# Hybrid decoder trunk on one core: VectorE keeps modulation steps back, SyncE loads the bias rows of branches B and C

## The chip, the cores and the metric

One core of a Trainium2 chip runs the whole program. The time is the device time of one execution in microseconds (us). The engines run side by side and meet through semaphores: TensorE (PE, matmuls), VectorE (DVE), ScalarE (ACT), GpSimd (POOL), and SyncE (SP), which here does nothing but issue DMAs. PEclk in a view is the granted clock of TensorE as a share of its full 2.4 GHz; 0.50 is its other level, 1.2 GHz.

## The reference

Two layers over x of 256 tokens by 1024. Each layer has a mixer with three attention branches and then a channel mixer, dense in layer 0 and with 8 experts in layer 1. Both are modulated by vectors made from a conditioning vector c. Cut to what matters here:

```python
for l in range(DEPTH):
    mod = jax.nn.silu(c) @ w_mod[l] + b_mod[l]
    sh1, sc1, g1, sh2, sc2, g2 = jnp.split(mod[:, None, :], 6, axis=-1)
    h = rms_norm(x, norm_mix_g[l]) * (1.0 + sc1) + sh1
    x = x + g1 * hybrid_mixer(h, w_in[l], ..., rel_bias, w_br_a[l], w_br_b[l], w_br_c[l], w_out[l])
    h = rms_norm(x, norm_ffn_g[l]) * (1.0 + sc2) + sh2
    f = swiglu(h, ...) if l % 2 == 0 else moe_swiglu(h, ...)
    x = x + g2 * f
return rms_norm(x, final_norm_g)
```

The product of silu(c) with w_mod (1024 by 6144 in each layer) is the modulation. It is a product with one row, and VectorE does it while TensorE does the rest.

`hybrid_mixer` projects h by w_in, runs differential attention (A, 4 heads), dilated attention (B, 6 heads in 3 groups) and forgetting attention (C, 6 heads), lifts each to 1024 columns, gates and adds them (`merged`) and projects by w_out. A and B add a bias to the scores that depends on the distance of the tokens.

## The kernel before

**Stages.** Start (modulation part 0 of layer 0), mixer of layer 0, dense channel mixer, mixer of layer 1, experts. All weights are float32. A weight is split into a high part and a rest, and each product is three matmuls: high by high, low by high, high by low (L1168 to L1170).

**Units.** In the mixers SP loads everything in units of up to 512 KB (L713, or L716 and L717 for a unit of two pieces) into a ring `raw` of R = 6 slots. A unit is either weights or a modulation step. They are numbered here in the order of loading over the whole kernel: W232 is a unit of weights, M226 a modulation step, and unit k lies in slot k mod 6. Before SP issues the load of unit k it waits until VectorE is done with unit k-6: `low_done` if that was a weight unit, `mod_used` if it was a modulation step. SP's loads go out strictly in this order.

**What becomes of a unit.** Of weights, ScalarE makes `w_hi` (`high`, L932, up to three units ahead of TensorE), VectorE makes `w_lo` as the difference (`use`, L1693), then TensorE multiplies. A modulation step is VectorE's alone: L1703 multiplies the unit by one value of c per partition and adds it to an accumulator `mod`. `mod_sum` later adds up the partitions on TensorE.

**Order.** `mixer_ops` writes one list for each mixer: the projections of the first head pair and of the first values, then 20 tasks (`t`). Each task is one block of one head pair: `scores` (TensorE, then VectorE adds the bias and takes the extreme, L1749, then ScalarE's exp, L978), `weigh` (VectorE, L1756 to L1762), `finish` of the task before, some units of weights, `turn_out`, `turn_probs` (TensorE turns the probabilities, ScalarE copies them to `prob_t`, L986; from task 8 on VectorE copies one half of them, L1771), `norm_out`, the rest of the units, and `values` (L1372). Modulation steps are woven in between these at even spacing, up to some way before the end of the last merge. `Plan` then numbers slots and semaphore counts. VectorE takes the units that stand up to one weight unit ahead of TensorE's place in the list (`ahead`), each engine running through the same list in order.

**Bias rows.** The bias of branch A is loaded at the start. That of B and C (3 transfers of 768 KB and one of 128 KB) is issued from ScalarE's own queue in `bias_of_b_and_c` (L916, L918) in layer 0, just ahead of the exp of task 2; VectorE waits for it (`bias_late`) at task 8.

Of the kernel before, what the change touches and what calls it, by code (L numbers as in the profile page):

```python
# [30 lines left out]
P = 128  # L31
S = 256
# [5 lines left out]
A_HEADS, B_HEADS, C_HEADS, GROUPS = 4, 6, 6, ((128, 1), (512, 4), (2048, 16))  # L38
G = len(GROUPS)
# [10 lines left out]
N_BIAS = 2 * A_HEADS + G * B_HEADS  # L50
# [6 lines left out]
NJ = 384  # L57
# [164 lines left out]
class Plan:  # L222


    def __init__(self, w):
        self.raw_n = self.split_n = self.mod_n = 0
        self.landed = [0] * R
        self.cumsum = 0
        self.owner = [None] * R
        self.segments = {}  # L230
        self.last_misc = {}
        self.units = {}
        self.bank = [0, 0]
        self.turned = self.upper = 0
        self.sums = 0
        self.groups = 0
        self.gain_used = None
        self.qk_ready, self.v_ready = {}, {}
        self.qk_turn = 0
        self.misc = 1  # L240
        self.outs_ready = {}
        self.part_ready = {}
        self.tasks = self.scores = 0
        start = mod_ops(0, 0, w)
        self.segment("start", start[:2] + [("x", None, {})] + start[2:])
        self.segment("mix0", mixer_ops(0, w))

    def unit(self, u):
        u.raw = self.raw_n % R
        self.landed[u.raw] += 16 if u.beside is None else 32  # L250
        u.landed = self.landed[u.raw]
        u.waits = self.owner[u.raw]
        if u.mod is None:
            u.split = self.split_n
            u.hl = self.split_n % H
            self.split_n += 1
            self.owner[u.raw] = ("split", u.split)
        else:
            u.nth = self.mod_n
            self.mod_n += 1  # L260
            self.owner[u.raw] = ("mod", u.nth)
        self.raw_n += 1
# [92 lines left out]
def trunk(nc, x_in, c, norm_mix_g, norm_ffn_g, w_mod, b_mod, w_in, b_forget, lam_q1, lam_k1, lam_q2, lam_k2,  # L355
# [24 lines left out]
    with ExitStack() as ctx:  # L380
# [15 lines left out]
        mod = place("mod", [P, 3, 2 * D])  # L396
# [37 lines left out]
        bias = place("bias", [P, N_BIAS + 1, S])  # L434
# [65 lines left out]
        scratch = nc.dram_tensor("bias_rows", [N_BIAS + 1, NJ], F32, kind="Internal").ap()  # L500
# [13 lines left out]
        bias_rows = sem("bias_rows")  # L514
        bias_landed = sem("bias_landed")
        bias_late = sem("bias_late")
# [101 lines left out]
        def flat_scores(half):  # L618
            return ps[:, 2 + 2 * half:4 + 2 * half, :].rearrange("p b n -> p (b n)")
# [39 lines left out]
        def tile_done(engine, i, unit, a):  # L659
# [3 lines left out]
            else:  # L663
                engine.wait_ge(units_done, unit.split + 1)

        def unit_view(ring, slot, u):
            n, width = u.shape
            return ring[:, slot, 0:n * width].rearrange("p (k n) -> p k n", k=n)
# [29 lines left out]
        def _(sp):  # L698
            def load_segment(name):
                for kind, u, a, _ in plan.segments[name][1]:  # L700
                    if kind == "x":
                        sp.dma_start(x[:], x_in[0].rearrange("(i p) d -> p i d", p=P)).then_inc(x_landed, 16)
                    elif kind == "gain":
                        if a["used"] is not None:
                            sp.wait_ge(misc_read, a["used"])
                        src = gains[a["src"]]
                        src = src[a["l"]] if a["src"] != "final_norm_g" else src
                        sp.dma_start(gain[:], src.partition_broadcast(P)).then_inc(gain_landed, 16)
                    elif u is not None:
                        if u.waits is not None:  # L710
                            sp.wait_ge(low_done if u.waits[0] == "split" else mod_used, u.waits[1] + 1)
                        if u.beside is None:
                            sp.dma_start(unit_view(raw, u.raw, u), u.src).then_inc(raw_landed[u.raw], 16)  # L713
                        else:
                            view, left = unit_view(raw, u.raw, u), u.src.shape[2]
                            sp.dma_start(view[:, :, 0:left], u.src).then_inc(raw_landed[u.raw], 16)  # L716
                            sp.dma_start(view[:, :, left:], u.beside).then_inc(raw_landed[u.raw], 16)  # L717
# [18 lines left out]
            k = 2 + 6 * DENSE_LOOPS  # L736
# [106 lines left out]
        def _(act):  # L843
# [60 lines left out]
                    act.dma_start(dst, src).then_inc(consts_landed, 16)  # L904
            act.wait_ge(bias_rows, 16)

            def toeplitz(row, count):
                return bass.AP(scratch.tensor, row * NJ, [[1, P], [NJ, count], [1, S]])  # L910

            def bias_of_b_and_c():

                r = 2 * A_HEADS
                for gr in range(G):
                    act.dma_start(bias[:, r + gr:r + G * B_HEADS:G, :], toeplitz(r + gr * B_HEADS, B_HEADS))\  # L916
                        .then_inc(bias_late, 16)
                act.dma_start(bias[:, N_BIAS:N_BIAS + 1, :], toeplitz(N_BIAS, 1)).then_inc(bias_late, 16)  # L918

            def turn_high(k, scale=1.0):  # L920

                for n in range(4):
# [11 lines left out]
            def mixer(l):  # L934
                _, ops = plan.segments[f"mix{l}"]
                for kind, unit, a, ahead in ops:
# [33 lines left out]
                        copy_part(a)  # L970
                    elif kind == "scores":
                        pair, i = tasks[a["t"]]
                        if (l, a["t"]) == (0, 2):
                            bias_of_b_and_c()
                        for half in range(2):
                            act.wait_ge(biased, 2 * a["n"] + half + 1)
                            view = by_map(prob[:, half], maps(pair), i)
# [9 lines left out]
                    elif kind == "turn_out":  # L987
                        _, i = tasks[a["t"]]
# [631 lines left out]
        def _(dve):  # L1620
            V = nc.vector
            STT, TT, TS = V.scalar_tensor_tensor, V.tensor_tensor, V.tensor_scalar
            count = [0]
# [93 lines left out]

            def mixer(l):
                _, ops = plan.segments[f"mix{l}"]
                for kind, unit, a, ahead in ops:  # L1720
                    own_first = kind in ("lift", "out") and a["last"]
                    for u in ahead * (not own_first):
                        use(u)
                    if kind == "forget_turn":
                        dve.wait_ge(forget_mm, l + 1)
                        for i in range(NT):
# [9 lines left out]
                    elif kind == "scores":  # L1736
# [9 lines left out]
                        for half in range(2):  # L1746
                            r = bias_of(pair, half)

                            V.tensor_tensor_reduce(by_map(prob[:, half], n, i), by_map(flat_scores(half), n, i),  # L1749
                                                   bias[:, r:r + n, P * (1 - i):S], -1.0, 3e38, ALU.add, ALU.min,  # L1750
                                                   stat[:, NMAX + half:NMAX + half + 1]).then_inc(biased, 1)
                    elif kind == "weigh":
                        pair, i = tasks[a["t"]]
                        RDEN = RDENS[a["t"] % 2]
# [9 lines left out]
                    elif kind == "turn_probs":  # L1764
                        pair, i = tasks[a["t"]]
                        if pair >= 4:
                            if a["n"]:
                                dve.wait_ge(values_done, a["n"])
                            dve.wait_ge(probs_turned, a["turned"] + 2)
                            width = maps(pair) * (i + 1) * P  # L1770
                            V.tensor_copy(prob_t[:, 1, 0:width], flat_scores(1)[:, 0:width]).then_inc(pt_up, 1)  # L1771
                    elif kind == "finish":

                        pair, i = tasks[a["t"]]
# [56 lines left out]
                            TT(x[:, i, cols], x[:, i, cols], lifted[:], ALU.add).then_inc(x_ready, 1)  # L1831
                            dve.wait_ge(x_ready, 8 * l + 2 * a["n"] + i + 1)
                    for u in ahead * own_first:
                        use(u)

            def dense():
                low = dense_low
# [286 lines left out]
```

## Time and profile before

| what | value |
|---|---|
| time, median of 3 runs | 1982.76 us (1980.11 to 1983.51) |
| the profiled execution | 1982.27 us |
| its span in the trace | 1980.5 us |
| TensorE busy | 1880.3 us |
| VectorE busy | 1545.7 us |
| ScalarE busy | 1238.9 us |
| mixer of layer 0 | 43 to 405 us |
| dense channel mixer | 405 to 598 us |
| mixer of layer 1 | 598 to 960 us |
| experts | 960 us to the end |

All times inside the trace count from the start of the span. The time of an execution is 1.8 us longer than its span. Busy shares are averages over stages with different limits; what counts for the change is which wait of TensorE ends last at a place in the mixers.

### The profile page before, as it was taken

The page shows a single profiled execution, that of the slowest core. Times are in us where ns is not written, and L with a number is a line of the kernel's source. Part 1 is how long each engine was busy: PE and PEld are TensorE (multiplying, and loading weights), DVE is VectorE, ACT ScalarE, POOL GpSimd, SP SyncE. Part 2 cuts the span into 40 slices and gives each one's busy share as a digit, 9 for nine tenths or more (in the row PEclk, how much of TensorE's full clock was granted, in tenths as well). Part 3 has the DMA queues.
Part 4 walks back from the last instruction along what each step waited for, and adds up shares of the span by engine and source line. Part 5 has one row for each costly group of instructions (what it writes and reads, how often), then busy time and mean ns, then how long its engine had stood idle before and what let it go on. Part 6 is the DMA issues. An engine that isn't in the chain of part 4 may idle for free.

```text
span 1980.5 us, 30936 instructions
## 1 busy us (share of the span) xinstructions
PE 1880.3 (95%) x10098; PEld 1601.2 (81%) x10098; DVE 1545.7 (78%) x1993; ACT 1238.9 (63%) x1607; POOL 26.8 (1%) x37
## 2 busy tenths in 40 slices
PE   3999998899998999989799999999999999999996
PEld 3789886799997798867688888888888888888885
DVE  6776677654556865665699998999989999899997
ACT  2454443465545445434588787887878778787784
POOL 2000000000000000000100000000000000000000
PEclk8999998999999999999799999999999999999998
DMA  9985677556665854756299999998999999999992
GB/s 293 295 240 163 200 230 235 161 171 190 190 181 185 228 160 130 230 186 239 92 377 375 322 382 334 375 375 321 383 332 375 374 325 382 329 375 377 326 380 107
DMA packets 327332, 541.09 MB, mean 273 GB/s; under 512 B 20499, under 2 KB 140105, under 8 KB 327257
## 3 DMA queue, kind: packets, MB, share of 16 engines
q1 hardware_dynamic: 318354, 534.85, 78.6%
q10 hardware_dynamic: 8552, 5.15, 0.9%
q8 instruction: 45, 0.74, 0.2%
q0 software_dynamic: 352, 0.12, 0.1%
q14 instruction: 29, 0.24, 0.0%
HBM read 538.96 MB, written 1.09 MB: 273 GB/s over the span
## 4 chain that ended last, share of the span: by engine, by line
PE 86%; DVE 8%; issue 2%; ACT 2%; DMA 1%; SPq 0%; DVEq 0%; ACTq 0%
PE ps L1168 26%; PE ps L1170 25%; PE ps L1169 25%; DVE mod L1703 2%; PE ps L1372 2%; PE ps L1522 2%; DVE w_lo L1693 2%; PE ps L1499 1%; PE ps L1327 1%; DMA raw<-in_w_mod 1%; PE ps L1209 1%; PE ps L1347 1%; ACT prob L978 1%; DVE merged L1817 1%; DVE lifted L1814 1%
## 5 line engine op out<-in xcount | busy, mean ns | idle before, releaser
L1919 DVE TENSOR_TENSOR e_lo<-e_raw,e_hi 128x1024 fp32r<-128x1024 f32 x672 | 786.7, 1220 | 29.0 <-ACT e_hi L1055 12.2
L1055 ACT ACTIVATE e_hi<-e_raw 128x1024 fp32r<-128x1024 f32 x672 | 704.5, 1062 | 160.6 <-PE ps L1170 160.5
L1168 PE MATMUL ps<-e_hi,xg_hi 128*128 128x512 f32 x896 | 355.0, 396 | 1.4 <-issue 1.4
L1170 PE MATMUL ps<-e_hi,xg_lo 128*128 128x512 f32 x896 | 350.0, 391 | 0.0
L1169 PE MATMUL ps<-e_lo,xg_hi 128*128 128x512 f32 x896 | 349.6, 390 | 0.0
L1693 DVE TENSOR_TENSOR w_lo<-raw,w_hi 128x1024 fp32r<-128x1024 f32 x184 | 219.6, 1199 | 94.4 <-ACT w_hi L932 90.5
L1168 PE MATMUL ps<-ht_hi,w_hi 128*128 128x256 f32 x864 | 250.4, 290 | 8.5 <-ACT vals L952 5.7
L1170 PE MATMUL ps<-ht_hi,w_lo 128*128 128x256 f32 x864 | 246.3, 285 | 0.0
L1169 PE MATMUL ps<-ht_lo,w_hi 128*128 128x256 f32 x864 | 246.2, 285 | 0.0
L932 ACT ACTIVATE w_hi<-raw 128x1024 fp32r<-128x1024 f32 x184 | 189.0, 1035 | 77.8 <-PE ps L1170 46.0
L1170 PEld LDWEIGHTS ps<-e_hi,xg_lo 128*128 128x128 f32 x896 | 168.6, 188 | 36.2
L1168 PEld LDWEIGHTS ps<-e_hi,xg_hi 128*128 128x128 f32 x896 | 168.8, 188 | 34.9 <-issue 1.6
L1169 PEld LDWEIGHTS ps<-e_lo,xg_hi 128*128 128x128 f32 x896 | 169.0, 189 | 33.5
L1168 PEld LDWEIGHTS ps<-ht_hi,w_hi 128*128 128x128 f32 x864 | 167.4, 194 | 15.4 <-issue 10.0
L1168 PE MATMUL ps<-e_hi,he_hi 128*128 128x512 f32 x448 | 174.9, 390 | 1.4 <-DVE he_lo L1924 1.4
L1170 PE MATMUL ps<-e_hi,he_lo 128*128 128x512 f32 x448 | 174.4, 389 | 0.0
L1169 PE MATMUL ps<-e_lo,he_hi 128*128 128x512 f32 x448 | 174.3, 389 | 0.0
L1169 PEld LDWEIGHTS ps<-ht_lo,w_hi 128*128 128x128 f32 x864 | 167.6, 194 | 1.0 <-issue 0.2
L1170 PEld LDWEIGHTS ps<-ht_hi,w_lo 128*128 128x128 f32 x864 | 167.4, 194 | 0.0
L1168 PE MATMUL ps<-w_hi,ht_hi 128*128 128x512 f32 x384 | 158.3, 412 | 7.2 <-DVE w_lo L1693 6.3
L1170 PE MATMUL ps<-w_hi,ht_lo 128*128 128x512 f32 x384 | 152.2, 396 | 0.0
L1169 PE MATMUL ps<-w_lo,ht_hi 128*128 128x512 f32 x384 | 152.1, 396 | 0.0
(226 smaller groups left out, 2317.0 us busy)
## 6 DMA issues: line engine op xcount, KB each, us to landing
e_raw<-in_w_exp_gate SPq DMA_DIRECT2D x224, 512.0 KB, 5.5
e_raw<-in_w_exp_up SPq DMA_DIRECT2D x224, 512.0 KB, 6.0
e_raw<-in_w_exp_down SPq DMA_DIRECT2D x224, 512.0 KB, 5.4
raw<-in_w_in SPq DMA_DIRECT2D x136, 512.0 KB, 5.1
raw<-in_w_mod SPq DMA_DIRECT2D x96, 512.0 KB, 5.1
raw<-in_w_ff_gate SPq DMA_DIRECT2D x22, 512.0 KB, 4.4
raw<-in_w_ff_up SPq DMA_DIRECT2D x22, 512.0 KB, 4.0
raw<-in_w_ff_down SPq DMA_DIRECT2D x22, 512.0 KB, 4.4
```

What stands on the lines that cost most here:

```text
L932: A(unit_view(w_hi, u.hl, u), unit_view(raw, u.raw, u), copy).then_inc(high_done, 1)
L978: A(view, view, ACT.Exp, scale=-1.0, bias=stat[:, NMAX + half:NMAX + half + 1], accum_out=stat[:, DEN + half:DEN + half + 1]).then_inc(exp ...
L1055: A(e_hi[:, hl, :], e_raw[:, slot, :], copy).then_inc(e_high, 1)
L1168: mm(dst, lhs[0], rhs[0], start=start, stop=False)
L1169: mm(dst, lhs[0], rhs[1], start=False, stop=False)
L1170: return mm(dst, lhs[1], rhs[0], start=False, stop=stop)
L1209: mm(ps[:, XT[n][kb // 2], at_:at_ + P], x[:, i, kb * P:(kb + 1) * P], diag[:, i, :], start=True, stop=True).then_inc(xt_done, 1)
L1372: last = mm(dst, prob_t[:, half, at_:at_ + P], vals[:, kb, col:col + width], start=s_ == 0, stop=s_ == len(steps) - 1)
L1522: last = mm(ps[:, banks[kb // 4], (kb % 4) * P:(kb % 4 + 1) * P], src[:, i, kb * P:(kb + 1) * P], pick[:, i, :], start=i == 0, stop=i == N ...
L1693: TT(unit_view(w_lo, u.hl, u), unit_view(raw, u.raw, u), unit_view(w_hi, u.hl, u).bitcast(F32), ALU.subtract).then_inc(low_done, 1)
L1703: STT(acc, raw[:, u.raw, :], cs[:, kb:kb + 1], acc, ALU.mult, ALU.add).then_inc(mod_used, 1)
L1919: TT(e_lo[:, k % HE, :], e_raw[:, k % RE, :], e_hi[:, k % HE, :].bitcast(F32), ALU.subtract)\
```

## The change

**Modulation steps.** VectorE no longer does a modulation step where the list has it. `take` puts it into `kept`; when a third comes, the oldest is done. Kept steps are done: before a weight unit, those with a number up to the unit's `needs` (the highest modulation step whose slot is reused by that unit or one before it, as `Plan` now records); one after the scores of each task; up to two after each task's `turn_probs`; all of them before a `mod_sum` or `turn_merged`.

**Bias rows.** ScalarE no longer issues them. SP does, in its own order of loads: one group at the scores of each of the tasks 1, 2 and 3 of layer 0, the row of C at those of task 4.

```diff
@@ Plan
+        self.mod_needed = -1
...
         u.waits = self.owner[u.raw]
+
+        if u.waits is not None and u.waits[0] == "mod":
+            self.mod_needed = max(self.mod_needed, u.waits[1])
+        u.needs = self.mod_needed
@@ SP, load_segment
+                    elif kind == "scores" and name == "mix0" and 0 < a["t"] <= G + 1:
+                        gr = a["t"] - 1
+                        r = 2 * A_HEADS + gr
+                        sp.wait_ge(bias_rows, 16)
+                        if gr < G:
+                            rows = (bias[:, r:2 * A_HEADS + G * B_HEADS:G, :], toeplitz(2 * A_HEADS + gr * B_HEADS, B_HEADS))
+                        else:
+                            rows = (bias[:, N_BIAS:N_BIAS + 1, :], toeplitz(N_BIAS, 1))
+                        sp.dma_start(*rows).then_inc(bias_late, 16)
@@ ScalarE
-            def bias_of_b_and_c():
...
-                        if (l, a["t"]) == (0, 2):
-                            bias_of_b_and_c()
@@ VectorE, mixer
+                kept = []
+
+                def catch_up(count):
+                    for _ in range(min(count, len(kept))):
+                        use(kept.pop(0))
+
+                def take(u):
+                    if u.mod is not None:
+                        kept.append(u)
+                        catch_up(len(kept) - 2)
+                    else:
+                        catch_up(sum(k.nth <= u.needs for k in kept))
+                        use(u)
+
                 for kind, unit, a, ahead in ops:
                     own_first = kind in ("lift", "out") and a["last"]
                     for u in ahead * (not own_first):
-                        use(u)
+                        take(u)
+                    if kind in ("mod_sum", "turn_merged"):
+                        catch_up(len(kept))
...
+                        catch_up(1)
                     elif kind == "weigh":
...
+                        catch_up(2)
                     elif kind == "finish":
...
                     for u in ahead * own_first:
-                        use(u)
+                        take(u)
```

Three places show how the instructions move. The first is VectorE at the opening of layer 1's mixer, from the split of the normed input (`ht_lo`) on; `w_lo` rows are weight units, `mod` rows modulation steps, the rows with `prob,stat<-ps,bias` are the scores of a task, the RECIPROCAL begins the weighing of task 0. Before:

```order
L1678 TENSOR_TENSOR ht_lo<-scaled,ht_hi 128x256 x8
L1693 TENSOR_TENSOR w_lo<-raw,w_hi 128x1024 x2
L1703 SCALAR_TENSOR_TENSOR mod<-raw,cs,mod 128x1024
L1693 TENSOR_TENSOR w_lo<-raw,w_hi 128x1024 x2
L1703 SCALAR_TENSOR_TENSOR mod<-raw,cs,mod 128x1024
L1693 TENSOR_TENSOR w_lo<-raw,w_hi 128x1024 x2
L1749 ISA prob,stat<-ps,bias 128x128
L1749 ISA stat 128x1
L1749 ISA prob,stat<-ps,bias 128x128
L1749 ISA stat 128x1
L1756 RECIPROCAL stat<-stat 128x2
```

Now:

```order
L1681 TENSOR_TENSOR ht_lo<-scaled,ht_hi 128x256 x8
L1696 TENSOR_TENSOR w_lo<-raw,w_hi 128x1024 x6
L1769 ISA prob,stat<-ps,bias 128x128
L1769 ISA stat 128x1
L1769 ISA prob,stat<-ps,bias 128x128
L1769 ISA stat 128x1
L1706 SCALAR_TENSOR_TENSOR mod<-raw,cs,mod 128x1024
L1777 RECIPROCAL stat<-stat 128x2
L1780 SCALAR_TENSOR_TENSOR stat<-stat,neg_lam 128x1
L1783 SCALAR_TENSOR_TENSOR prob<-prob,stat 128x128
L1696 TENSOR_TENSOR w_lo<-raw,w_hi 128x1024 x2
L1706 SCALAR_TENSOR_TENSOR mod<-raw,cs,mod 128x1024 x3
```

The two steps among the first six weight units, M226 and M229, have moved: M226 behind the scores of task 0, M229 behind two weight units more. The first weight unit behind the weighing is W232, which lies in M226's slot; of the three steps at the end, M229, M233 and M235, the last lies in M229's slot.

The second place is VectorE at the end of layer 0's tasks, from W140 (the first row) through the two lifts of the last branch to the last units of its merge. Before:

```order
L1693 TENSOR_TENSOR w_lo<-raw,w_hi 128x1024
L1693 TENSOR_TENSOR w_lo<-raw,w_hi 128x512
L1693 TENSOR_TENSOR w_lo<-raw,w_hi 128x1024
L1814 SCALAR_TENSOR_TENSOR lifted<-tanh_g,ps 128x512
L1817 TENSOR_TENSOR merged<-merged,lifted 128x512
L1814 SCALAR_TENSOR_TENSOR lifted<-tanh_g,ps 128x512
L1817 TENSOR_TENSOR merged<-merged,lifted 128x512
L1693 TENSOR_TENSOR w_lo<-raw,w_hi 128x1024 x4
L1693 TENSOR_TENSOR w_lo<-raw,w_hi 128x512
```

Now:

```order
L1696 TENSOR_TENSOR w_lo<-raw,w_hi 128x1024
L1696 TENSOR_TENSOR w_lo<-raw,w_hi 128x512
L1696 TENSOR_TENSOR w_lo<-raw,w_hi 128x1024
L1836 SCALAR_TENSOR_TENSOR lifted<-tanh_g,ps 128x512
L1839 TENSOR_TENSOR merged<-merged,lifted 128x512
L1836 SCALAR_TENSOR_TENSOR lifted<-tanh_g,ps 128x512
L1839 TENSOR_TENSOR merged<-merged,lifted 128x512
L1706 SCALAR_TENSOR_TENSOR mod<-raw,cs,mod 128x1024
L1696 TENSOR_TENSOR w_lo<-raw,w_hi 128x1024 x2
L1706 SCALAR_TENSOR_TENSOR mod<-raw,cs,mod 128x1024
L1696 TENSOR_TENSOR w_lo<-raw,w_hi 128x1024 x2
L1696 TENSOR_TENSOR w_lo<-raw,w_hi 128x512
```

The last two steps, M137 and M139, now stand behind the lifts. The weight units behind them are W143 and W144, then W145, W146 and W147; W143 lies in M137's slot, W145 in M139's.

The third place is SP's queue at the opening of layer 0's mixer, from W27 to W36 before, and the same with the bias groups now. Before:

```order
L713 DMA raw<-in_w_in 128x2x512
L713 DMA raw<-in_w_mod 128x1024 x2
L713 DMA raw<-in_w_in 128x2x512 x2
L713 DMA raw<-in_w_mod 128x1024
L713 DMA raw<-in_w_in 128x2x512
L713 DMA raw<-in_w_mod 128x1024 x2
L713 DMA raw<-in_w_in 128x2x512
```

Now:

```order
L731 DMA raw<-in_w_in 128x2x512
L731 DMA raw<-in_w_mod 128x1024
L726 DMA bias<-bias_rows 128x6x256
L731 DMA raw<-in_w_mod 128x1024
L731 DMA raw<-in_w_in 128x2x512 x2
L731 DMA raw<-in_w_mod 128x1024
L731 DMA raw<-in_w_in 128x2x512
L731 DMA raw<-in_w_mod 128x1024
L726 DMA bias<-bias_rows 128x6x256
L731 DMA raw<-in_w_mod 128x1024
L731 DMA raw<-in_w_in 128x2x512
```

Bias group 0 now stands between M28 and M29, ahead of W30 and W31; group 1 between M34 and M35, ahead of W36. VectorE's step M24, whose slot W30 takes, has moved there from ahead of W25 to right ahead of W30.

## Rows read from the trace of the kernel before

**Rows 1.** The page, busy time of each engine, share of the span, instructions.

```profile
PE 1880.3 (95%) x10098; PEld 1601.2 (81%) x10098; DVE 1545.7 (78%) x1993; ACT 1238.9 (63%) x1607; POOL 26.8 (1%) x37
```

**Rows 2.** The page, the chain of work that ended last.

```profile
PE 86%; DVE 8%; issue 2%; ACT 2%; DMA 1%; SPq 0%; DVEq 0%; ACTq 0%
```

**Rows 3.** Stretches: start:end length, PE, PEld, DVE, ACT, POOL busy, PEclk, DMA, GB/s.

```profile
43.00:405.00 362.00, 342.26 (x2031) 292.94 (x2032) 253.57 (x472) 170.24 (x323) 2.91 (x4) 0.96 0.69 214
...
960.00:1980.50 1020.50, 996.39 (x4615) 828.58 (x4613) 923.80 (x915) 779.97 (x815) 1.80 (x1) 0.99 0.93 340
```

**Rows 4.** PE's waits from 290 to 330: us in total, times, longest.

```profile
PE ps L1372 <- issue: 3.5, 3, 2.2
PE ps L1168 <- DVE w_lo L1693: 1.1, 1, 1.1
```

**Rows 5.** DMA issues, KB, us to landing: whole span, from 624.5, from 324.3.

```profile
raw<-in_w_in SPq DMA_DIRECT2D x136, 512.0 KB, 5.1
...
raw<-in_w_mod SPq DMA_DIRECT2D x1, 512.0 KB, 4.0
...
raw<-in_w_in SPq DMA_DIRECT2D x1, 512.0 KB, 3.6
```

**Rows 6.** The page, costliest groups: busy, mean ns of one, idle before.

```profile
L1693 DVE TENSOR_TENSOR w_lo<-raw,w_hi 128x1024 fp32r<-128x1024 f32 x184 | 219.6, 1199 | 94.4 <-ACT w_hi L932 90.5
...
L932 ACT ACTIVATE w_hi<-raw 128x1024 fp32r<-128x1024 f32 x184 | 189.0, 1035 | 77.8 <-PE ps L1170 46.0
```

**Rows 7.** Timeline of VectorE, opening of layer 1's mixer: start, us, instruction.

```profile
612.57 1.28 DVE L1703 SCALAR_TENSOR_TENSOR mod<-raw,cs,mod 128x1024 f32<-128x1024 f32 x1
...
624.93 0.08 DVE L1749 DVE_READ_ACCUMULATOR2_ANT stat<- 128x1 f32 x1
```

**Rows 8.** Timeline of PE, opening of layer 1's mixer.

```profile
627.99 0.49 PE L1168 MATMUL ps<-w_hi,ht_hi 128*128 128x512 f32 x1
...
634.70 0.39 PE L1168 MATMUL ps<-w_hi,ht_hi 128*128 128x512 f32 x1
...
638.02 0.50 PE L1168 MATMUL ps<-w_hi,ht_hi 128*128 128x512 f32 x1 [0.21 <-DVE w_lo L1693]
```

**Rows 9.** DMA issues from 83.2 to 89.7, beside the bias rows.

```profile
raw<-in_w_in SPq DMA_DIRECT2D x2, 512.0 KB, 9.9
```

**Rows 10.** Timeline of PE, layer 0's mixer and the dense stage's begin.

```profile
73.94 0.50 PE L1168 MATMUL ps<-w_hi,ht_hi 128*128 128x512 f32 x1
...
91.37 0.33 PE L1347 MATMUL ps<-ident,prob 128*128 128x128 f32 x1 [1.65 <-DVE prob L1762]
93.11 0.50 PE L1168 MATMUL ps<-w_hi,ht_hi 128*128 128x512 f32 x1 [1.41 <-DVE w_lo L1693]
...
103.70 0.36 PE L1168 MATMUL ps<-ht_hi,w_hi 128*128 128x256 f32 x1 [2.16 <-ACT vals L952]
...
395.55 0.79 PE L1209 MATMUL ps<-diag,x 128*128 128x128 f32 x2 [3.40 <-DVE diag L1643]
```

**Rows 11.** Timeline of ScalarE and its queue, tasks 1 and 2 of layer 0.

```profile
83.71 4.31 ACTq L916 DMA_DIRECT2D bias<-bias_rows  x2
...
89.60 0.40 ACT L978 ACTIVATE prob<-prob,stat 128x128 f32<-128x128 f32 x1 [4.84 <-issue]
```

**Rows 12.** Timeline of VectorE, tail of layer 0's mixer.

```profile
348.48 0.69 DVE L1817 TENSOR_TENSOR merged<-merged,lifted 128x512 f32<-128x512 f32 x1
```

**Rows 13.** Timeline of PE, tail of layer 0's mixer.

```profile
350.48 0.50 PE L1168 MATMUL ps<-w_hi,ht_hi 128*128 128x512 f32 x1 [0.34 <-DVE w_lo L1693]
...
356.06 0.39 PE L1168 MATMUL ps<-w_hi,ht_hi 128*128 128x512 f32 x1
```

**Rows 14.** Timeline of VectorE, late tasks of layer 0.

```profile
312.49 0.28 DVE L1771 COPY prob_t<-ps 128x128 f32<-128x128 f32 x1
```

**Rows 15.** PE's waits from 845 to 870, late tasks of layer 1.

```profile
PE ps L1372 <- issue: 1.2, 2, 0.9
```

**Rows 16.** Stretches after two idle times of PE: columns as in rows 3.

```profile
104.50:107.90 3.40, 3.40 (x19) 3.40 (x18) 3.03 (x5) 1.43 (x2) 0.00 (x0) 0.50 1.02 327
...
394.60:401.40 6.80, 5.85 (x27) 5.85 (x28) 3.23 (x9) 3.27 (x8) 0.00 (x0) 0.50 0.24 80
```

More of the change, by code:

```diff
@@ L664, in tile_done, with toeplitz @@
                 engine.wait_ge(units_done, unit.split + 1)
+        def toeplitz(row, count):
+            return bass.AP(scratch.tensor, row * NJ, [[1, P], [NJ, count], [1, S]])
         def unit_view(ring, slot, u):
@@ L905, in _ @@
             act.wait_ge(bias_rows, 16)
-            def toeplitz(row, count):
-                return bass.AP(scratch.tensor, row * NJ, [[1, P], [NJ, count], [1, S]])
-            def bias_of_b_and_c():
[L914 to L918, printed above, removed]
             def turn_high(k, scale=1.0):
```

## Prediction

> **What bounds the kernel now.** I read the busy shares first: TensorE (PE) works 95% of the span, VectorE 78%, ScalarE 63% [rows 1]. The chain that ends last is PE for 86% and VectorE for 8% [rows 2]. So only what makes PE idle, or slows its clock, moves the time. Third, the stretch: layer 0's mixer lasts 362 us, with PE busy in 342 [rows 3]; the change touches the two mixers alone, so that a perfect one could win some 20 us in each. Fourth, PE's waits, here in the late tasks of layer 0: 3.5 us ahead of the values matmuls, the longest 2.2, and 1.1 for a w_lo [rows 4]. No weight load is among them. That is where I look for what the change does.
>
> I number units in the order in which SP loads them (W: weights, M: a modulation step); unit k lies in slot k mod 6, so its load waits for VectorE's use of unit k-6.
>
> **The price of a load asked for late.** A load takes 5.1 us from issue to landing in the median, a lone one 3.6 to 4.0 [rows 5]; I take 3.9. Then come ScalarE's w_hi, 1.04 us, and VectorE's w_lo, 1.20 [rows 6]: PE can start 6.1 us after the load's issue. Loads that follow at once land some 1.3 apart: the experts' loads average 340 GB/s [rows 3], 1.5 us for 512 KB, pauses included.
>
> The change lets VectorE put a modulation step off until its slot is "needed". But the test asks only that the step runs before VectorE itself comes to the weights of that slot; the load lies between the two. Where nothing stands between the kept step and those weights, all 6.1 us are exposed. The order rows show three such places.
>
> **A. Opening of layer 1's mixer.** Before, M226 ran at 612.57 [rows 7] and W232 was wanted by PE at 627.99 [rows 8]. Now M226 runs behind the first scores, whose last part is at 624.93 [rows 7], and ends at 626.2. Load of W232 issued 626.25, landed 630.15, w_hi 631.2, w_lo 632.4: +4.4. W234's load is behind it in the queue (landed 632.75, w_lo 635.0), then comes M229, to 636.2, and load 235 waits for that: landed 640.15. M235 stands ahead of W236 on VectorE and ends at 641.4; load 236 lands 1.3 later, its w_lo ends at 643.7, where PE wanted it at 634.70 [rows 8]: +9.0. The scores of task 1 stand behind W236 on VectorE, so their exp, weighing and turn come late too, and W238 starts at about 648.4 instead of 638.02 [rows 8], +10.4. Steps that then run inside VectorE's waits for exp give 0.7 back: **+9.7**, bounds 4.4 (only the first wait counts) and 12.
>
> **B. Opening of layer 0's mixer, with the bias rows.** M24, which ran ahead of W25, now stands right ahead of W30 and ends at about 71.6 (weighing of task 0, W27, then the step of 1.2). The queue holds by then M28, bias group 0 (768 KB) and M29. What bias rows do to weight loads: of the loads issued while ScalarE issues them, two land after 9.9 us [rows 9], not 5.1 [rows 5]; a third of those 4.8 is 1.6. Load 30 lands between 75.5 (as if alone) and 77.1; I take 76.8, w_lo at 79.1. ScalarE waits in order for load 30 with the copy of task 0's prob_t behind it, so PE stops ahead of task 0's values, and W30 starts at 79.7, not 73.94 [rows 10]: +5.8. Loads 36 and 42, behind bias groups 1 and 2, keep VectorE late; on the other side ScalarE's stall goes. Its exp at 89.60 is 4.84 us late, as two of the bias issues alone take its sequencer 4.31 from 83.71 [rows 11]; PE then stood 1.65 and 1.41 us [rows 10]. With these 3.1 given back, weighing of task 2 is +6.5. Then M40, M41 and M43 stand in a row behind the turn of task 2, ahead of the output's norm (2.7 us), W44 and the scores of task 3. PE, which waits there for vals behind that task's exp already, comes to W44 at 112.9 instead of 103.70 [rows 10]: **+9.2**, bounds 4 (the first wait, less part of the stall given back) and 12.
>
> Here a rule speaks. The Trainium skill, "DMA: Bandwidth & Descriptors", section "Issuing engines are not separate DMA queues", says that issuing from another engine saves only sequencer time, usually small beside the transfer; by that rule the 3.1 us would not come back, as in rival 3. Here 4.31 us of issue stood in ScalarE's way [rows 11], so the row speaks against "small".
>
> **C. Tail of layer 0's mixer.** M135, M137 and M139 are kept past the last turns. M137 now stands right ahead of W143, in whose slot it lies, M139 ahead of W145. Before, M137 ran between the last turns. Now it follows the two lifts, whose last part is at 348.48 [rows 12], from 349.2 to 350.4; load 143 issued 350.45, landed 354.35, w_lo 356.6, against 350.48 on PE [rows 13]: +6.1. W144's w_lo ends at 357.9, M139 at 359.1, load 145 lands at 363.05, w_lo 365.3 against 356.06 [rows 13]: **+9.2**, bounds 6.1 and 13. Layer 1's tail has nothing of the kind: its steps end earlier.
>
> **D. Gains.** From task 8 on, VectorE copies half of prob_t itself, and did modulation steps ahead of it: that COPY at 312.49 [rows 14] is what the 2.2 us of rows 4 wait for. Kept steps now follow the copy. PE's waits of this kind are 3.5 and 1.1 us in layer 0 [rows 4] and 1.2 in layer 1 [rows 15], 5.8 in all. I take **-4.0**, as COPY still waits for ScalarE's half and for a w_lo; bounds -0.3 and -9 (all of it, and 1.7 of slow clock behind each layer's). VectorE's waits for exp in the other tasks are not PE's and give nothing. No step is added or dropped: VectorE and SP have as many instructions as before, ScalarE four issues fewer and SP four more.
>
> **Clock.** After PE stood 2.16 us, to 103.70 [rows 10], its granted clock was 0.50 (1.2 GHz) for 3.4 us [rows 16]; after 3.40, to 395.55 [rows 10], for 6.8 [rows 16]. A and C bring waits of 4 to 9 us. At least 3.4 us at half clock behind the last of each cost 1.7 per place: **+3.4**, bounds 0 and 10. In B such stretches exist already [rows 16] and are exchanged for others.
>
> **Sum:** 9.7 + 9.2 + 9.2 - 4.0 + 3.4 = +27.5 us. The profiled execution took 1982.27, 0.5 below the median of 1982.76: about **2010 us**. Ends: 4.4 + 4 + 6.1 - 9 + 0 = +5.5 and 12 + 12 + 13 - 0.3 + 10 = +47; they aren't all met at once.
>
> **Rivals.**
> 1. *Half the stalls* (0.18): only the first wait of each place reaches PE; PE, running later, finds the second load landed. 4.4 + 5.8 + 6.1 - 4.0 = +12: 1994. For: VectorE runs a weight unit ahead of PE. Against: the second loads wait for steps that stand behind the first late unit.
> 2. *Every wait slows the clock* (0.10): six new waits, each with 3.4 to 6.8 us at 0.50 behind it (5.1, half of it lost), are 15 where I took 3.4 and what they replace in B: some 10 us more, 2020. For: rows 16. Against: slow matmuls hide part of the next load.
> 3. *SP pays for the bias issue as ScalarE did* (0.05): issues that took 4.31 us [rows 11] hold up the weight loads behind them, and the 3.1 us do not come back: 2013. By the rule of the Trainium skill named above, the place of an issue hardly counts, which gives the same time.
> 4. *Faster, the other side* (0.10): kept steps fill VectorE's waits for exp, and reloads still land in time. Then the 3.1 us of stall, the 1.7 of slow clock behind it and D's 4.0 are won: -8.8, 1973. It decides at one point: whether W30, W143 and W232 have 6.1 us between the kept step and PE's want. For: VectorE has slack, 78% busy. Against: in the order nothing but the weighing of task 0 stands between M226 and W232, and nothing at all between M137 and W143.
> 5. *No change* (0.05): gains and one or two small waits cancel, within 4 us.
>
> **How the numbers follow.** Forecast 0.52, rivals as given. About 0.2% (4 us) is what a measurement of this kernel can tell. Faster 0.10 is rival 4; same 0.05 is rival 5; the rest, 0.85, is slower. The range from 1990 to 2022 holds the forecast's case and rivals 1 to 3 without their tails, some 8 in 10; it leaves out rivals 4 and 5.
>
> **What would show it.** Right: ScalarE's w_hi waits for its raw load at about 627 to 630, 351 to 354 and 72 to 77; PE stands there 4 to 6 us for w_lo or prob_t; layer 1's mixer is about 10 us longer, layer 0's about 17, the other stages alike. The exp of task 2 has no issue wait, and COPY stands ahead of the modulation steps. Wrong: those loads land before ScalarE asks for them; PE's new gaps are below 3 us; the bias transfers hold W36 and W42 so long that B alone exceeds 12; or the mixers become shorter.

## The result and the profile after

The changed kernel takes 2018.16 us (median of 4 runs, 2017.18 to 2019.94), the kernel before 1981.67 beside it (1980.11 to 1983.51): a ratio of 1.0185, 95% interval 1.0172 to 1.0197. It is 36.5 us slower; the forecast was 27.5 slower, and 2018 lies in the range of 1990 to 2022. The profiled execution of the changed kernel has a span of 2017.4 us, 36.9 more than before.

The page of the kernel after, busy time of each engine and the chain that ended last:

```profile
PE 1889.6 (94%) x10098; PEld 1608.6 (80%) x10098; DVE 1546.4 (77%) x1993; ACT 1240.0 (61%) x1607; POOL 26.8 (1%) x37
...
PE 84%; DVE 8%; DMA 3%; ACT 2%; issue 2%; SPq 0%; DVEq 0%; ACTq 0%
```

The same instructions, as many as in [rows 1]. But the chain has 3% of DMA, which was 1% [rows 2]: loads now stand on the path. Stretches of the kernel after, cut at the same places of the program (columns as in [rows 3]):

```profile
43.00:429.00 386.00, 344.69 (x2032) 295.25 (x2033) 254.09 (x471) 170.60 (x324) 3.10 (x4) 0.94 0.65 201
429.00:622.00 193.00, 187.81 (x1328) 176.74 (x1327) 103.88 (x133) 110.90 (x138) 3.21 (x3) 0.99 0.64 185
622.00:997.50 375.50, 347.99 (x2061) 296.61 (x2061) 237.50 (x444) 171.51 (x320) 7.18 (x9) 0.95 0.59 180
997.50:2017.40 1019.90, 996.23 (x4614) 828.55 (x4613) 923.84 (x915) 780.03 (x815) 1.80 (x1) 0.99 0.93 341
```

Layer 0's mixer lasts 386 us instead of 362 [rows 3], layer 1's 375.5 instead of 362. The dense stage (193.0) and the experts (1019.9, before 1020.5 [rows 3]) are as before. PE's busy time rose by 9 us with the same matmuls: that part is slow clock (0.94 and 0.95 in the mixers, 0.96 and 0.97 before). The rest is waiting. ScalarE's waits, from 43 to 997 in the kernel after (us in total, times, longest):

```profile
ACT w_hi L937 <- DMA raw<-in_w_in: 59.0, 18, 9.5
```

Before, that row read 8.8 us in three waits. Where it happens shows at the three places of the prediction. **Layer 0's opening**, timeline of the kernel after:

```profile
68.80 0.43 SPq L726 DMA_DIRECT2D bias<-bias_rows  x1
...
70.16 1.28 DVE L1706 SCALAR_TENSOR_TENSOR mod<-raw,cs,mod 128x1024 f32<-128x1024 f32 x1
...
71.47 0.99 SPq L731 DMA_DIRECT2D raw<-in_w_in  x2
...
78.61 1.06 ACT L937 ACTIVATE w_hi<-raw 128x1024 fp32r<-128x1024 f32 x1 [9.51 <-DMA raw<-in_w_in]
...
80.00 0.80 PE L1171 MATMUL ps<-w_hi,ht_hi 128*128 128x512 f32 x1 [8.05 <-ACT qkt L952]
...
107.74 1.22 DVE L1696 TENSOR_TENSOR w_lo<-raw,w_hi 128x1024 fp32r<-128x1024 f32 x1 [4.55 <-ACT w_hi L937]
108.89 3.67 DVE L1706 SCALAR_TENSOR_TENSOR mod<-raw,cs,mod 128x1024 f32<-128x1024 f32 x3
...
118.48 0.55 PE L1171 MATMUL ps<-ht_hi,w_hi 128*128 128x256 f32 x1 [6.44 <-ACT vals L957]
```

The step at 70.16 is M24. SP issues load 30 the moment it ends, at 71.47, with a bias group 2.7 us ahead of it. ScalarE sat 9.51 us until that load landed, and the copy of `qkt` stood behind it, for which PE waited 8.05. The row at 107.74 is W42, late again, and the three steps M40, M41 and M43 come behind it, not during the wait. The last row is the matmul that began at 103.70 before [rows 10].

**Layer 1's opening**, timeline of the kernel after:

```profile
648.76 1.28 DVE L1706 SCALAR_TENSOR_TENSOR mod<-raw,cs,mod 128x1024 f32<-128x1024 f32 x1
...
654.05 1.06 ACT L937 ACTIVATE w_hi<-raw 128x1024 fp32r<-128x1024 f32 x1 [4.50 <-DMA raw<-in_w_in]
...
656.42 0.50 PE L1171 MATMUL ps<-w_hi,ht_hi 128*128 128x512 f32 x1 [4.35 <-DVE w_lo L1696]
...
663.87 1.28 DVE L1706 SCALAR_TENSOR_TENSOR mod<-raw,cs,mod 128x1024 f32<-128x1024 f32 x1 [2.51 <-DMA raw<-in_w_mod]
...
665.62 1.06 ACT L937 ACTIVATE w_hi<-raw 128x1024 fp32r<-128x1024 f32 x1 [7.48 <-DMA raw<-in_w_in]
...
667.99 0.79 PE L1171 MATMUL ps<-w_hi,ht_hi 128*128 128x512 f32 x1 [3.12 <-DVE w_lo L1696]
```

M226 ends at 650.04, and W232 starts on PE 6.4 us later; M235 at 663.87 waits for its own load, and W236 comes behind it. These are the matmuls of 627.99 and 634.70 in [rows 8]. **Layer 0's tail**, timeline of the kernel after:

```profile
362.41 1.28 DVE L1706 SCALAR_TENSOR_TENSOR mod<-raw,cs,mod 128x1024 f32<-128x1024 f32 x1
...
363.72 8.95 SPq L731 DMA_DIRECT2D raw<-in_w_in  x3
...
367.44 1.06 ACT L937 ACTIVATE w_hi<-raw 128x1024 fp32r<-128x1024 f32 x1 [9.26 <-DMA raw<-in_w_in]
...
369.81 0.79 PE L1171 MATMUL ps<-w_hi,ht_hi 128*128 128x512 f32 x1 [6.45 <-DVE w_lo L1696]
...
370.99 1.28 DVE L1706 SCALAR_TENSOR_TENSOR mod<-raw,cs,mod 128x1024 f32<-128x1024 f32 x1
...
376.22 1.06 ACT L937 ACTIVATE w_hi<-raw 128x1024 fp32r<-128x1024 f32 x1 [6.40 <-DMA raw<-in_w_in]
...
378.59 0.50 PE L1171 MATMUL ps<-w_hi,ht_hi 128*128 128x512 f32 x1 [1.26 <-DVE w_lo L1696]
```

M137 ends at 363.69 and SP issues at 363.72; the load lands 3.7 us later and W143 starts on PE 6.1 us after the issue. Then the same for M139 and W145. These are the matmuls of [rows 13]. **The gain** is there too, late in layer 0, timeline of the kernel after:

```profile
328.45 0.28 DVE L1792 COPY prob_t<-ps 128x128 f32<-128x128 f32 x1
328.65 2.47 DVE L1706 SCALAR_TENSOR_TENSOR mod<-raw,cs,mod 128x1024 f32<-128x1024 f32 x2
...
329.41 0.55 PE L1375 MATMUL ps<-vals,prob_t 128*128 128x64 f32 x4
```

The copy stands ahead of two steps, and the values matmul shows no wait, where the copy of [rows 14] cost 2.2 us [rows 4].

**Three small waits** that the forecast does not have stand elsewhere. Timeline of PE in the kernel after, and the last of these matmuls before:

```profile
143.30 0.36 PE L1171 MATMUL ps<-ht_hi,w_hi 128*128 128x256 f32 x1 [1.36 <-ACT vals L957]
...
285.17 1.12 PE L1394 MATMUL ps<-mod,ones 128*128 128x512 f32 x2 [1.34 <-DVE mod L1706]
...
716.84 0.36 PE L1171 MATMUL ps<-ht_hi,w_hi 128*128 128x256 f32 x1 [2.27 <-ACT vals L957]
```

```profile
679.09 0.35 PE L1168 MATMUL ps<-ht_hi,w_hi 128*128 128x256 f32 x1 [0.98 <-ACT vals L952]
```

Before, the first two showed no wait. Each of the three is longer by about one modulation step (1.28 us). Ahead of the first and the third, VectorE runs two kept steps behind `turn_probs`, and so right ahead of the output's norm, the next scores and what ends in `vals`. The second is `mod_sum`, which waits for the step done just ahead of it. All three stand in every kernel below that keeps steps in these tasks (runs 2 to 7, 9 and 10), and in no other.

Comparing the same matmul before and after gives the shift by place. Layer 0's opening, up to the first matmul behind it that keeps its distance (126.05 before, 143.30 now): +17.2 us. The late tasks of layer 0, from +17.7 to +13.2: -4.5. Layer 0's tail, from there to +24.3: +11.0. Layer 1's opening, up to W238 (638.02 [rows 8], now 673.56), from +23.8 to +35.5: +11.7. Layer 1's late tasks: -2.2. Of the remaining 4 us, 1.3 are the wait at 716.84; the rest is on balance slow clock in layer 1 that comes and goes with executions (last section).

### The profile page after: what moved, and what is told of

Same layout as the page of the kernel before. It is cut to its first block, busy times and chain, and to the rows that moved or that the text cites. A ratio compares the mean times of both kernels' runs of the same rounds, so it can differ in the third digit from the quotient of the medians.

```text
span 2017.4 us, 30935 instructions
## 1 busy us (share of the span) xinstructions
PE 1889.6 (94%) x10098; PEld 1608.6 (80%) x10098; DVE 1546.4 (77%) x1993; ACT 1240.0 (61%) x1607; POOL 26.8 (1%) x37
## 4 chain that ended last, share of the span: by engine, by line
PE 84%; DVE 8%; DMA 3%; ACT 2%; issue 2%; SPq 0%; DVEq 0%; ACTq 0%
PE ps L1171 25%; PE ps L1173 25%; PE ps L1172 25%; DMA raw<-in_w_in 2%; DVE mod L1706 2%; PE ps L1525 2%; PE ps L1375 1%; PE ps L1502 1%; PE ps L1330 1%; DVE w_lo L1696 1%; DMA raw<-in_w_mod 1%; PE ps L1350 1%; ACT w_hi L937 1%; PE ps L1212 1%; DVE lifted L1836 1%
## 5 line engine op out<-in xcount | busy, mean ns | idle before, releaser
L1171 PE MATMUL ps<-w_hi,ht_hi 128*128 128x512 f32 x384 | 163.1, 425 | 31.1 <-DVE w_lo L1696 19.1
```

Of the source, the lines that this page charges most:

```text
L1171: mm(dst, lhs[0], rhs[0], start=start, stop=False)
```

## The experiments

The theory: a kept step stands so close ahead of the weights in its slot that the load in between is exposed. Rivals: the bias groups in SP's queue are the cost; steps in bunches on VectorE are; or something else in keeping steps. Each kernel is timed beside the kernel before (1982.7 to 1983.5 us).

**1. Bias move alone.** VectorE takes steps where the list has them:

```diff
                     if u.mod is not None:
-                        kept.append(u)
-                        catch_up(len(kept) - 2)
+                        use(u)
```

> The kernel after, but VectorE does every modulation step where the list has it, as before: only the bias rows' move to SyncE is left. Late-load theory (the cost is that a kept step stands right ahead of the weights in its slot): without kept steps the bias groups delay loads 30, 36 and 42 by some 2 us each, most of which hides, and ScalarE's stall of 3.1 us is gone: 1979 to 1986. Rival, the bias transfers in SyncE's queue are what makes layer 0's opening 17 us longer: 1988 to 1998, with TensorE waiting there for weights.

Measured 1982.73 us, ratio 0.9996 (0.9986 to 1.0007): no difference. ScalarE's exp of task 2 no longer waits for an issue, yet nothing is won. Timeline of PE in this kernel:

```profile
92.17 0.50 PE L1171 MATMUL ps<-w_hi,ht_hi 128*128 128x512 f32 x1 [0.42 <-DVE w_lo L1696]
...
103.56 0.36 PE L1171 MATMUL ps<-ht_hi,w_hi 128*128 128x256 f32 x1 [4.01 <-ACT vals L957]
```

The first is the matmul of 93.11, which had waited 1.41 [rows 10]: PE is a microsecond early, and then waits 4.01 for vals where it waited 2.16. The vals stand behind task 3's exp, that behind VectorE's scores, and those behind the norm of the outputs and W44. VectorE ends that stretch, so the stall that went was slack.

**2. Kept steps alone.** The bias rows go back to ScalarE:

```diff
@@ SP
-                    elif kind == "scores" and name == "mix0" and 0 < a["t"] <= G + 1:
...
@@ ScalarE
+                        if (l, a["t"]) == (0, 2):
+                            bias_of_b_and_c()
```

> The kernel after, but ScalarE issues the bias rows just ahead of the exp of task 2, as before: only the kept steps are left. Late-load theory: openings and tail stay expensive, load 30 lands some 4 us after its issue instead of 7.1, so layer 0's opening costs 9 to 14 us instead of 17: 2010 to 2016. Rival (bias transfers): the opening of layer 0 costs under 7 us, 2001 to 2008.

Measured 2012.30, ratio 1.0149 (1.0131 to 1.0166). 29.0 us with the kept steps alone, -0.6 with the bias move alone, 36.5 with both: some 8 us come from the two together. By the same matmuls layer 0's opening costs 12.8 us here instead of 17.2. The other 3 to 4 lie where no bias group stands: the tail, for one, costs 9.2 instead of 11.0, as a stretch of slow clock behind it (0.76 from 388 to 395 of the kernel after) is missing here. Why that differs is not shown.

**3. Bias groups later.** The whole change, groups at tasks 4 to 6, the row of C at 7:

```diff
-                    elif kind == "scores" and name == "mix0" and 0 < a["t"] <= G + 1:
-                        gr = a["t"] - 1
+                    elif kind == "scores" and name == "mix0" and 4 <= a["t"] <= G + 4:
+                        gr = a["t"] - 4
```

> The kernel after, but SyncE loads the bias groups at the scores of tasks 4, 5 and 6 and the row of C at task 7, instead of 1 to 4. Queue theory (kept steps alone cost 29 us, the bias move alone nothing, both together 8 more than the sum, because bias groups 0 to 2 stand ahead of loads 30, 36 and 42 whose units are already late): 2008 to 2013, layer 0's opening as long as with kept steps alone. Rival (bias rows in SyncE's queue cost that wherever they are): 2015 to 2020.

Measured 2010.35, ratio 1.0130 (1.0113 to 1.0148). The 8 us are gone, and the opening costs 12.3 us (between 60 and 130 of the trace before), much as in run 2. With run 1, where the same place in the queue cost nothing: the bias rows cost where they stand ahead of a load that is late already.

**4. Nothing kept in the tail.** From the turn of task 17's output on, `take` uses steps at once:

```diff
-                    if u.mod is not None:
+                    if u.mod is not None and not tail:
...
+                    if (kind, a.get("t")) == ("turn_out", 17):
+                        tail.append(True)
-                    if kind in ("mod_sum", "turn_merged"):
+                    if kind in ("mod_sum", "turn_merged") or tail:
                         catch_up(len(kept))
```

> The kernel after, but from the turn of task 17's output on nothing is kept: every step still kept is done there and the later ones where the list has them. Late-load theory: the 11 us that the trace of after lost between 347 and 385 come back and nothing else moves: 2005 to 2009. Rival (TensorE's clock and the lifts, not the loads, make the tail long): 2013 or more.

Measured 2009.74, ratio 1.0136 (1.0119 to 1.0153): 8.4 us back, just short of the 9 to 13 expected. In its trace the tail costs nothing: PE is 13.3 us late ahead of it (at 330 of the trace before) and 13.4 behind it (at 360).

**5. Nothing kept in the openings.** Steps are kept from the scores of task 4 on:

```diff
-                    if u.mod is not None:
+                    if u.mod is not None and keeping[0]:
...
+                    if (kind, a.get("t")) == ("scores", 4):
+                        keeping[0] = True
```

> The kernel after, but steps are kept only from the scores of task 4 on, in both layers: the openings are as in the kernel with the bias move alone, the tail as in after. Late-load theory: the 17 us of layer 0's opening and the 12 of layer 1's come back: 1986 to 1992. Rival (time is lost all along the mixers, not at the openings): 2000 or more.

Measured 1986.57, ratio 1.0017 (1.0008 to 1.0027): 31.6 of the 36.5 us are the two openings (28.9 by the matmuls above). With run 4's 8.4 that is more than the loss, as the gain of the late tasks stands against them.

**6. Three units' notice.** A weight unit asks for the steps that the unit three places later will need:

```diff
+AHEAD = 3
...
+        reach = [u.needs for u in units]
+        for k, u in enumerate(units):
+            u.needs = reach[min(k + AHEAD, len(units) - 1)]
```

> The kernel after, but a weight unit's needs are those of the unit three places later in the order of loading, so that a kept step is done at least three units ahead of the weights in its slot. Late-load theory: the waits for loads at both openings and at the tail are gone and the gain of the late tasks stays (6.7 in the trace of after): 1975 to 1986. Rival (bias transfers): 1988 to 1996, since the bias rows stay where they are. If the distance has nothing to do with it: 2012 to 2020.

Measured 1989.54, ratio 1.0032 (1.0020 to 1.0045), outside the band of the theory and in that of the bias transfers. Layer 1's opening (+0.7) and the tail (+0.7) are cured, layer 0's opening is not (+9.9 between 60 and 130 of the trace before). Since the bias groups were still there, the rival was tried next.

**7. Three units' notice, bias rows on ScalarE.** The edits of 2 and 6 together.

> The kernel with kept steps and the bias rows on ScalarE, and with a weight unit's needs those of the unit three places later. Beside the same with the bias rows on SyncE (1989.5): if what is left there of layer 0's opening (11 us) is the bias groups in the queue: 1975 to 1983. Rival, bunching (three steps in a row on VectorE ahead of a norm and the next scores, whatever the queue holds): 1985 to 1991.

Measured 1988.10, ratio 1.0025 (1.0013 to 1.0036): the rival's band. What is left there is not the bias groups. Timeline of this kernel around W42:

```profile
101.14 1.22 DVE L1700 TENSOR_TENSOR w_lo<-raw,w_hi 128x1024 fp32r<-128x1024 f32 x1 [5.21 <-ACT w_hi L939]
102.28 3.67 DVE L1710 SCALAR_TENSOR_TENSOR mod<-raw,cs,mod 128x1024 f32<-128x1024 f32 x3
...
111.87 0.55 PE L1175 MATMUL ps<-ht_hi,w_hi 128*128 128x256 f32 x1 [6.40 <-ACT vals L959]
```

Both things are there, a late load (5.21) and three steps behind it. Run 8 holds the loads alone.

**8. The order of before, with loads held.** SP alone waits longer in layer 0:

```diff
+HOLD = {30: 26, 34: 30, 35: 31, 40: 36, 41: 38}
...
+                        if name == "mix0" and u.nth_load in HOLD:
+                            sp.wait_ge(low_done, plan.splits[HOLD[u.nth_load]] + 1)
```

> The kernel before, with its order on every engine; only SyncE waits longer ahead of five loads of layer 0: load 30 until W26 is split, 34 until W30, 35 until W31, 40 until W36, 41 until W38, which is about when kept steps free those slots; the loads behind them in its queue wait too. Late-load theory: that alone costs 5 to 11 us of the opening, without any bunching of steps: 1988 to 1995. Rival (bunched steps on VectorE are the cost): 1981 to 1986.

Measured 1985.61, ratio 1.0024 (1.0013 to 1.0034): 2.9 us, the rival's band. Timeline of this kernel around W42:

```profile
93.05 2.48 DVE L1710 SCALAR_TENSOR_TENSOR mod<-raw,cs,mod 128x1024 f32<-128x1024 f32 x2
...
96.83 1.23 DVE L1700 TENSOR_TENSOR w_lo<-raw,w_hi 128x1024 fp32r<-128x1024 f32 x1 [1.31 <-ACT w_hi L939]
...
106.54 0.35 PE L1175 MATMUL ps<-ht_hi,w_hi 128*128 128x256 f32 x1 [4.94 <-ACT vals L959]
```

ScalarE waits for loads here much as in run 7 (15.4 us in five waits from 60 to 110, against 20.3 in seven from 60 to 115). But two steps run inside the wait, and VectorE loses 1.31 instead of 5.21. Between 60 and 130 the matmuls shift by 3.8 us here, by 9.8 in run 7. So of run 7's opening late loads alone are at least some two fifths, and the order, which puts steps behind the late weights, at most the rest; 1.3 of that rest is the first of the three small waits. It is a bound and no more: load 30 is held too little here (ScalarE waits 1.38 us for it, 2.99 in run 7, where PE then stands 1.53 and here not at all).

**9. Three weight units' notice.** As run 7, but counted in weight units:

```diff
-            u.needs = reach[min(k + AHEAD, len(units) - 1)]
+            far = [j for j in range(k, len(units)) if units[j].mod is None][:AHEAD + 1]
+            u.needs = reach[far[-1]] if far else reach[k]
```

> As the kernel with three units' notice and the bias rows on ScalarE (1988.1), but the notice is counted in weight units: the needs are those of the third weight unit later, modulation steps between not counted. Late-load theory: with three units' notice load 30 still came 1 weight unit after M24, and loads 36 and 42 stood in SyncE's queue behind modulation loads whose slots were freed late; with three weight units the rest of layer 0's opening (8 to 10 us) comes back: 1975 to 1982. Rival (something else in keeping steps costs there, as the runs behind the scores of each task): 1985 to 1990.

Measured 1977.86, ratio 0.9976 (0.9966 to 0.9986): faster than before. Next to nothing is lost in either opening (+0.6 between 60 and 130, -0.5 in layer 1's), and the gain of the late tasks stays. Longer notice cures both halves: ScalarE waits 6.6 us in all for loads of `w_in` in the mixers, 59.0 in the kernel after and 8.8 before.

**10. The same with the bias rows on SyncE.** That is the whole change with the longer notice.

> The whole change (bias rows on SyncE, kept steps) with a notice of three weight units. Late-load theory: as with the bias rows on ScalarE, since the bias move alone is worth nothing: within 4 us of that run, 1975 to 1984. Rival (bias groups ahead of weight loads still cost beside kept steps): 4 us or more above it.

Measured 1978.09, ratio 0.9973 (0.9962 to 0.9985), within 0.3 us of run 9.

**11. Kept in task 18 alone.** Steps are kept between the weighing and the copy of that task:

```diff
+                    if (kind, a.get("t")) == ("weigh", 18):
+                        keeping[0] = True
...
                         catch_up(2)
+                        if a["t"] == 18:
+                            keeping[0] = False
+                            catch_up(len(kept))
```

> The kernel before with steps kept back in one place of each layer only, between the weighing of task 18 and the copy of its prob_t; bias rows on ScalarE as before. If the gain of the late tasks in the trace of after is the copy's (waits of 1.05 to 1.4 and 2.3 us ahead of TensorE in layer 0 and a stretch of slow clock behind them, 1.0 and 1.1 in layer 1): 1973 to 1980, faster than before. Rival (the gain there was only a delay of earlier tasks caught up): 1982 to 1985.

Measured 1974.12, ratio 0.9949 (0.9935 to 0.9963): with the next one the fastest, faster than both kernels. Beside the wait, the slow clock behind it is gone. The stretch behind that values matmul, first in the kernel before, then in this one:

```profile
312.70:322.90 10.20, 10.03 (x26) 7.19 (x27) 2.72 (x9) 2.02 (x6) 0.00 (x0) 0.50 0.49 182
```

```profile
308.60:318.80 10.20, 9.97 (x49) 7.47 (x47) 8.42 (x14) 4.14 (x11) 0.00 (x0) 1.00 0.86 286
```

49 matmuls instead of 26 in the same 10.2 us. By the shift of the same matmuls the copy's wait is worth 2.3 us and the clock behind it 4.2 more. That second part depends on the execution: in runs 1 and 8, which have the same wait of 2.15, the granted clock over the 10.2 us was 0.67 and 0.83 instead of 0.50, and by their matmuls the clock cost about 2.7 and 1.2 us.

**12. The same with the bias rows on SyncE.** Runs 11 and 1 together.

> Steps kept back in task 18 alone, as in the run that came out at 1974.1, and the bias rows on SyncE at the scores of tasks 1 to 4 as in the change. If the bias move is worth nothing because layer 0's task 3 waits for VectorE's norm anyway: 1972 to 1977, not to be told from that run. If ScalarE's stall of 3 us was worth its time: 1969 to 1971.5. If the bias groups cost: 1979 or more.

Measured 1973.75, ratio 0.9953 (0.9940 to 0.9967): not to be told from run 11. Both are some 4 us faster than runs 9 and 10, about what the three small waits come to (3.9 us), which they do not have; no run takes those waits away alone.

## Why the prediction came out as it did

- **A, layer 1's opening** (+9.7, and 1.7 of clock): +11.7. The price held: from load 232's issue to PE's start it is 6.3 us, 6.1 in the forecast, and both waits fall where they were put (+4.6 and +9.5, for +4.4 and +9.0).
- **C, the tail** (+9.2, and 1.7 of clock): +11.0 in the trace, 8.4 by run 4. The tails of runs 2 and 3 have the same two waits without the slow clock behind them and lose 9.2.
- **D, the gains** (-4.0): -6.7 (-4.5 and -2.2). The term was too small: its estimate counts the waits, and the clock that stays up behind them only in its bound of -9. Run 11, which has this alone, is 9.4 us faster than the kernel before.
- **B, layer 0's opening** (+9.2, bounds 4 to 12): **+17.2. This is the step that failed.** The waits are there, their sizes were off. Load 30 landed at 78.6, not 76.8, and held `qkt` too, so that PE stood from W27 on: its first wait cost 8.4 us, and with slow clock behind it (0.50 from 80.0 to 83.4) W30 began 10.1 late and not 5.8. The 3.1 us of ScalarE's stall that were given back are worth nothing (run 1: VectorE ends that stretch). Load 42 came late as well, with three steps behind it, so that task 3 was 14.8 us late and not 9.2; slow clock and the first of the small waits add the last 2.5. That steps run behind a late weight unit instead of during the wait was in the working only as a row of steps, without its price. Runs 7 and 8 put it at up to three fifths of run 7's opening; how it shares the 17.2 us with the late loads was not measured.
- **A term put at nothing.** Outside the three places the forecast has gains only. The kept steps that stand right ahead of a norm or of `mod_sum` cost 1.3 us in each of three places.
- **The total.** It lies in the range because the range is wide: B left its own bounds by 5 us, and D's larger gain took 2.7 back. One of the signs named for being wrong is met, as B alone exceeds 12. Its reason, bias groups that hold W36 and W42, is only a part: without them in the queue B is 12.8 (run 2). The mixers grew by 24 and 13.5 us, for about 17 and 10.
- **The rivals.** Half the stalls (1994), the other side (1973) and no change fell: the second waits reached PE (3.12 us in A, 1.26 in C, with slow matmuls ahead of them). Slow clock behind every wait came in part: PE's busy time rose by 9 us, where A, C and what B exchanged were to bring 3.4; its 2020 lies near the time mainly because B was larger. SP paying for the issue (2013) came in one half: the 3.1 us did not come back (run 1). But SP's issue of a bias group took 0.43 us (the row at 68.80), and what costs is the groups' place in the queue ahead of late loads (runs 2 and 3).
- **The rule.** ScalarE's stall was no small thing (4.31 us of issue [rows 11]) and it is gone in run 1, yet the time is the same (1982.73 us). The Trainium skill, "DMA: Bandwidth & Descriptors", section "Issuing engines are not separate DMA queues", says that another issuing engine saves only sequencer time. By that rule the move is worth next to nothing, which run 1 measures (0.9996), here because VectorE ended the stretch and not because the issue was short. Beside kept steps the place did count (36.5 us against 29.0), in part through the loads that stood behind the groups.

## What to carry to other kernels

A test for "is this buffer free in time" has to look ahead by the whole way of the refill, here issue, landing and two splits, some 6 us, and to count what else the queue must issue first; a test that only rules out a deadlock puts the refill on the path. Work that fills waits must run in the wait: ordered behind the late item, or ahead of something on the path, it adds to it. Before a stall is given a price, look at what the engine waits for next, since a stall ahead of another wait is slack.

## What the runs showed of the hardware

The clock does not fall at the same places in each execution. Layer 1's mixer is the same program in the kernel before and in run 1, and PE waited 2.54 us before and 2.50 there for vals, up to 658.23 and 657.46. The stretch behind that wait, first before, then in run 1:

```profile
658.20:661.60 3.40, 3.37 (x28) 3.40 (x29) 3.00 (x6) 2.42 (x4) 0.00 (x0) 1.00 0.30 97
```

```profile
657.50:660.90 3.40, 3.40 (x16) 3.40 (x17) 2.99 (x6) 2.19 (x3) 0.00 (x0) 0.51 0.29 102
```

28 matmuls against 16. Over that mixer such stretches make 4.9 us between two executions of the same instructions, by the shift of the same matmuls from 610 to 951 of the trace before, so a term of a few microseconds is read from several runs, or from the matmuls at either side of one place, and not from a span.
